# Moving ScalarE's warming Silu from ahead of the expert loop into each of its tiles

**Profiler page.** The page is one execution under the profiler, slowest core; times in us unless marked ns, Lnnn a source line. Parts: engine busy times, 40 slices in busy tenths (PEclk is TensorE's granted clock), DMA queues, the critical chain, the costliest instruction groups (busy, mean ns, idle before and its releaser), DMA issues.

```text
span 894.1 us, 19243 instructions
## 1 busy us (share of the span) xinstructions
PE 844.1 (94%) x5860; PEld 676.9 (76%) x5861; DVE 621.9 (70%) x1290; ACT 519.0 (58%) x962; POOL 256.8 (29%) x421
## 2 busy tenths in 40 slices
PE   6999999999999998999998889998989999999993
PEld 4888888888888886788876667775768788777882
DVE  3866666666667688543678848873849799977991
ACT  3775665747374767221241637673758688777870
POOL 4101101010102010000032244545355456655460
PEclk9999999999999999999998999999999999999997
DMA  9801010101010162354482877886699999999963
GB/s 327 276 26 37 12 48 0 47 0 47 7 40 23 48 184 77 141 188 146 142 306 95 331 254 252 307 289 165 251 312 359 302 385 391 376 301 366 391 248 47
DMA packets 54736, 168.71 MB, mean 189 GB/s; under 512 B 9584, under 2 KB 11952, under 8 KB 54704
## 3 DMA queue, kind: packets, MB, share of 16 engines
q1 hardware_dynamic: 47312, 143.12, 43.5%
q0 software_dynamic: 7376, 25.18, 10.7%
q10 hardware_dynamic: 16, 0.01, 0.0%
HBM read 144.54 MB, written 23.75 MB: 188 GB/s over the span
## 4 chain that ended last, share of the span: by engine, by line
PE 69%; issue 13%; POOL 6%; DVE 5%; POOLq 2%; DMA 2%; ACT 1%; DVEq 1%; ACTq 0%; SPq 0%
PE bank_j L1092 13%; PE bank_j L1093 12%; PE bank_j L1094 12%; PE bank_j L1158 7%; PE bank_j L1164 4%; PE bank_t L1086 2%; POOL tick L607 2%; PE bank_t L1230 2%; PE bank_o L1236 2%; POOL hn L644 1%; POOLq L655 1%; PE bank_s L1222 1%; PE bank_t L1256 1%; PE bank_s L1545 1%; POOL out_dram L649 1%
## 5 line engine op out<-in xcount | busy, mean ns | idle before, releaser
L1092 PE MATMUL bank_j<-w_high,rows_high 128*128 128x512 f32 x512 | 205.9, 402 | 0.8 <-DVE rows_low L2188 0.6
L1093 PE MATMUL bank_j<-w_low,rows_high 128*128 128x512 f32 x512 | 200.3, 391 | 0.0
L1094 PE MATMUL bank_j<-w_high,rows_low 128*128 128x512 f32 x512 | 200.3, 391 | 0.0
L607 POOL TENSOR_TENSOR tick<-mhalf 1x1 f32<-1x1 f32 x192 | 93.1, 494 | 164.4 <-DVE lg L2201 59.5
L2089 DVE TENSOR_TENSOR w_low<-w_res,w_high 128x1024 fp32r<-128x1024 f32 x96 | 114.1, 1217 | 4.4 <-ACT w_high L713 4.4
L1092 PEld LDWEIGHTS bank_j<-w_high,rows_high 128*128 128x128 f32 x512 | 96.2, 188 | 27.6 <-issue 7.1
L1094 PEld LDWEIGHTS bank_j<-w_high,rows_low 128*128 128x128 f32 x512 | 96.4, 188 | 20.7
L1093 PEld LDWEIGHTS bank_j<-w_low,rows_high 128*128 128x128 f32 x512 | 96.5, 188 | 18.3 <-issue 0.2
L713 ACT ACTIVATE w_high<-w_res 128x1024 fp32r<-128x1024 f32 x96 | 98.0, 1055 | 10.8 <-PE bank_j L1094 10.8
L1158 PE MATMUL bank_j<-hnT,w_res 128*128 128x128 f32 x512 | 60.3, 276 | 0.0
L1158 PEld LDWEIGHTS bank_j<-hnT,w_res 128*128 128x128 f32 x512 | 58.4, 192 | 0.9
(11 more groups left out here) (389 smaller groups left out, 1759.9 us busy)
## 6 DMA issues: line engine op xcount, KB each, us to landing
w_res<-in_w_gate_dram SPq DMA_DIRECT2D x48, 512.0 KB, 6.6
w_res<-in_w_up_dram SPq DMA_DIRECT2D x48, 512.0 KB, 6.8
bias<-in_w_down_dram SPq DMA_DIRECT2D x32, 512.0 KB, 8.0
slot_b<-in_w_gate_dram SPq DMA_DIRECT2D x16, 512.0 KB, 10.3
PT<-in_w_up_dram SPq DMA_DIRECT2D x16, 512.0 KB, 10.6
gmix<-in_w_down_dram SPq DMA_DIRECT2D x16, 512.0 KB, 7.3
h<-in_w_down_dram SPq DMA_DIRECT2D x16, 512.0 KB, 8.5
hn<-in_x_dram SPq DMA_DIRECT2D x8, 512.0 KB, 3.3
```

What stands on the lines that cost most here:

```text
L607: pool.tensor_tensor(tick[:, len(ticks):len(ticks) + 1], mhalf[0:1, 0:1], mhalf[0:1, 0:1], ALU.mult)
L1092: pe.matmul(out_, ah, bh, start=start, stop=False)
L1093: pe.matmul(out_, ah, bl, start=False, stop=False)
L1094: return pe.matmul(out_, al, bh, start=False, stop=stop)
```

**Timings so far.**

| what | value |
|---|---|
| median of three runs | 895.91 us (895.07 to 896.15) |
| the profiled execution's own time | 895.91 us |
| its span | 894.1 us |
| TensorE busy | 844.1 us, 94% |
| VectorE busy | 621.9 us, 70% |
| ScalarE busy | 519.0 us, 58% |
| share of the chain that ended last: TensorE, ScalarE | 69%, 1% |

**Computes.**

```python
for e in range(N_EXPERTS):
    h = jax.nn.silu(t @ w_gate[e]) * (t @ w_up[e])
    y = y + combine[:, e:e + 1] * (h @ w_down[e]).astype(jnp.float32)
```

**Patch.** The warming Silu ahead of the loop goes. A warming Silu stands in each tile of 128 rows, ahead of the first Silu's waits, and in each small tile, ahead of its waits.

```diff
@@ -1019,7 +1019,6 @@
             for i in range(5, 2 * FC):
                 split_hi(0, i, None)
             route_exp(TILES - EARLY, 2)
-            act.activation(warm[:, 0:1], warm[:, 1:2], ACT.Silu)
             act.wait_ge(dve_tab, 1)
@@ -1030,6 +1029,7 @@
                 for i in range(2 * FC, PIECES):
                     split_hi(e, i, t - 1)
+                act.activation(warm[:, 0:1], warm[:, 1:2], ACT.Silu)
                 silu(t, 0)
                 split(0, 2)
                 hidden_hi(t, 0)
```

**Effect.** The edit cost 0.6% of the run time.

The changed kernel takes 901.07 us (median), against 896.17 us for the kernel before, run beside it. The ratio is 1.006, with a 95% interval of 1.0044 to 1.0077, from 30 executions of the changed kernel and 7 of the kernel before. The lowest times are 900.0 and 895.07 us. Four executions in a slow state count in no ratio here: one of the changed kernel (4740 us) and three of the kernel before in the later rounds (993 to 3630 us). The forecast was 896.2 us, within 894.7 to 899.5.

The account below looks back on a forecast made before the run. TensorE, 94% busy, was taken to bound the expert stage. About 42 us more ScalarE work would fall nearly all into its waits, adding about zero; with 0.3 us allowed for tighter tiles, 896.2 us, range 894.7 to 899.5.

Parts of the forecast that it names:

- the count of loads: In the loop's two bodies: each execution loads once, 12 small tiles and 15 or 16 tiles, about 28 times 1.49 us.
- The margin: Behind the Silu of a tile without small ones: ScalarE idles 2.02 us, against 1.49 us added, so the path gains about zero.
- The tight tiles: A few tighter tiles in the loop: an allowance of 0.3 us for them in the forecast time.
- Small tiles: In each small tile the load fits into the Silu's 2.8 us wait for TensorE, 33.9 us over 12.
- the load ahead of the loop: Ahead of the loop: taking away the 1.28 us Silu table load gives nothing back, as ScalarE then idles.
- The way to the other side: Gaps around loads use up about 0.5 us margin; 28 tiles slip 0.25 us each: 7 us, 903 us; slower chance 0.25.

**Why the prediction was wrong.**

**The main cause.** The change costs 0.6% because its table loads stand inside the loop, two of them on ScalarE in each looped tile of 128 rows, not one. The warming Silu brings one of 1.28 us. The other, of 1.28 us as well, stands ahead of the tile's first copy, although a copy needs no table of its own here. With the Silu warmed again ahead of the loop, and all else as in the change, the loads were gone and the time was that of the kernel before (ratio 0.9997, 0.9979 to 1.0015). With the warming Silu moved ahead of the tile's copies, one load per tile was left and the ratio was 1.0014 (0.9991 to 1.0037), against 1.006 (1.0044 to 1.0077) with two. Among executions at the same mean granted clock of TensorE (0.988 or 0.989) the loss was 2.1 us with one load per tile and 4.5 us with two.

**The step that failed: the count of loads.** The prediction said that the load moves into the loop, and that each execution of a body loads once: 12 small tiles and 15 or 16 tiles, about 28 times 1.49 us, 42 us in all. The moving in was right, the count was not: the trace has 42 loads of 1.28 us, 15 of them at copies. It asked which function's table the bodies lack, and should have asked what the first activation of each body is, and what the table is known to be when it is reached. A tile is entered either from a small tile or past that loop. By the code, both ways came with Silu's table before. After the change one of them may come with another, since the first tile can be reached behind the routing's Exp, and the first activation behind the meeting point is a copy. The Trainium skill, page "ScalarE activation tables: per-element evaluation and per-set limits", section "Table sets in the compiler and the runtime", says that the back end places table loads block by block. The trace agrees: the 15 loads stand at the head of the tile's block, and the last tile, reached only behind a tile that ran a Silu, has none. The Trainium skill, page "ScalarE: Activation LUTs", section "Table sets: the hidden batching unit", says that cheap functions such as copy are part of every set; the copies of the kernel before, which ran behind Silu's table with no load, agree. Ahead of a copy at such a meeting point a load came all the same.

**The margin was right for what it counted.** The prediction found 2.02 us of idle ScalarE behind the Silu of a tile without small ones, against 1.49 us added. With 1.37 us of plain copies in that place three such tiles in a row grew by 0.02 us, and ScalarE still waited 0.60 and 0.19 us for TensorE. By the ratio of the kernel with those copies, 1.0019, one load per tile at that place would have meant 897.9 us, inside the forecast's range. What was added by the change is 2.77 us per tile, and the same three tiles grew by 1.07 us: past the margin, ScalarE itself sets the pace, with no idle time left from its first load to the end of the tile.

**The tight tiles were too cheap at 0.3 us in all.** The margins were read from one kind of tile. In three others ScalarE starts late, since a small tile ahead of them waits for a scatter-add. There the first copy is what VectorE waits for: it makes four low parts from ScalarE's four high parts before it takes the Silu's result. The load ahead of the first copy raised its wait for the first high part from 1.1 to 2.4 us, and in two of these tiles TensorE then stopped 1.3 and 0.8 us for the hidden columns, at full clock, where it had not stopped before; in the second the wait for the scatter-add was longer too, 2.2 us in place of 0.9. With both loads the Silu and VectorE's low parts were done within 0.1 us of each other. These two tiles grew by 2.1 and 1.7 us; the third grew by 2.5 us, but TensorE's clock fell in it. A single real load ahead of the first copy stopped TensorE for 1.5 us in one late tile, with the Silu long done. So the forecast followed the Silu alone, and in the late tiles the path runs by VectorE's low parts as well. Copies of 1.37 us behind the four high parts left that wait at 1.1 us. Whether a load in that place would be wholly free is open: the ratio with the copies there, 1.0019, has an interval from 0.9998 to 1.0039.

**Small tiles and the load ahead of the loop.** That the small tiles hide their load was right: in the trace, ScalarE still waited 9.4 us for TensorE ahead of their 12 Silus, of 33.9 before. Taking the load away ahead of the loop gave nothing that shows, as forecast: ScalarE idled 10.6 us for VectorE right behind that place before, and 12.5 us after the change.

**The way to the other side.** The prediction named 903 us, if each tile slipped by 0.25 us because gaps around a load used up the margin of 0.5 us. The side was right and the reason was not: the gaps behind a load were 0.01 us, the second load used the margin up, and the slip was uneven, from nothing to over 2 us per tile.

**What stays open.** Copies of nearly the same length in both places, without a load, gave 1.0039 (1.0019 to 1.0059). They added 2.53 us per tile against 2.77, and by the medians time on ScalarE accounts for about two thirds of the loss; whether a load costs something beyond its time is within the uncertainty. Which table the load at the copy brings in is not shown; the Silu four copies later loads again.

**What to carry to other kernels.**

An activation ahead of a loop that leaves the needed table behind is worth more than its own 1.5 us: it makes every way into the loop's bodies agree on the table, and takes the loads out of all of them. Before moving it, list each body's first activation, plain copies included, and the tables with which that body can be reached; then count the loads in the trace by line. When a margin of idle time is to absorb work, read it in the latest tile too, not only in the regular one, and on the engine that takes the results as well.

**What the hardware showed that was not expected.**

- A table load can stand ahead of a plain copy: 15 times 1.28 us, at a function that runs behind Silu's table without one.
- TensorE's granted clock fell to the lower level inside the stage in some profiles and not in others, in tiles that follow a small tile: 0.57 over 659 to 667 us in the changed kernel, 0.72 over 658 to 664 us with one load per tile, 0.58 and 0.57 over 528 to 532 us with extra copies in one place and in both, and 1.00 in these stretches in the kernel before and in the one with all its warming Silus and no load. There is one profile of each kernel, so whether the added work brings the fall on is not shown. In the 3 us ahead of the fall in the changed kernel TensorE was busy for 1.37 us, with waits for gathered rows. Beside the experiments, the 32 counted executions of the kernel before ran from 895.0 to 903.6 us, with mean granted clocks between 0.993 and 0.981, the slowest of them at the lowest clock.
